# A fused two-layer trunk: shorter top-16 searches in the routing, three prefetches placed apart, one activation placed earlier

## What was changed

- The second search of the routing (16 best of 16 x 16 sums) runs over 112 sums, 4 full rows of 16 and 12 rows of 4, instead of 256. Five short operations turn a place in this list back into its two ranks.
- For tiles 1 to 3 the first search reads the scores where they lie and writes values and places straight into their tables, in place of a copy in and two copies out for each piece. Tile 0 keeps the copies.
- The first three returned pieces of gates are asked for at entries 14, 19 and 26 of the later stream instead of all at entry 14.
- ScalarE's gelu of tile 1's dot products stands behind paired u chunk 20 (layer 0) and 23 (layer 1) instead of 22 and 24.

```diff
@@ -34,6 +34,9 @@
 CW = 256
 EPS = 1e-6
 LOWEST = -3.0e38
+FULL_A, FEW_B = 4, 4
+CANDS = FULL_A * TOPK + (TOPK - FULL_A) * FEW_B
+SHIFTED = FULL_A * TOPK // FEW_B - FULL_A
 FR = 112
 
 
@@ -97,10 +100,11 @@
 WEIGH_AT = ((46, 8), (30, 8))
 SOFT0_AT = (11, 14)
 SOFT1_AT = (27, W_PAIRS + 10)
-GELU1_AT = (22, 24)
+GELU1_AT = (20, 23)
 GATES0_END = (66, 92)
 GATES1_END = 190
 ADA_END = 24
+FETCH_AT = (14, 19, 26)
 HOT_ROW = (7, 8)
 PLACE = (1, 0, 2, 3)
 
@@ -191,6 +195,7 @@
         ident = kc[:, K_ID:K_ID + P]
         mask = kc[:, K_MASK:K_MASK + P]
         iota = kc[:, K_IOTA:K_IOTA + TOPK]
+        iota_shifted = kc[:, K_IOTA + SHIFTED:K_IOTA + SHIFTED + TOPK]
         iota_keys = kc[:, K_IOTA:K_IOTA + NK]
         one = kc[:, K_ONE:K_ONE + 1]
 
@@ -263,8 +268,10 @@
                 n, at = g * 256, 2 * g * 256
                 def cut(a, b, **dims):
                     return mem[:, a:b].rearrange("p (l k) -> p l k", **dims) if dims else mem[:, a:b]
-                self.cand = mem[:, 0:n].rearrange("p (h a b) -> p h a b", h=g, a=TOPK)
-                self.candf = cut(0, n, l=g)
+                best = cut(0, n, l=g)
+                self.candf = best[:, :, 0:CANDS]
+                self.cand_few = best[:, :, 0:FULL_A * TOPK].rearrange("p h (a b) -> p h a b", a=FULL_A)
+                self.cand_more = best[:, :, FULL_A * TOPK:CANDS].rearrange("p h (a b) -> p h a b", b=FEW_B)
                 self.pick1, self.pick2 = cut(n, 2 * n, k=TOPK), cut(0, n, k=TOPK)
                 self.stage = cut(n, n + g * NK, l=g)
                 self.tv, self.tif = cut(at, at + 256, l=LISTS), cut(at + 256, at + 512, l=LISTS)
@@ -272,6 +279,7 @@
                 self.tv4, self.ti4 = cut(at, at + k, l=g), cut(at + k, at + 2 * k, l=g).bitcast(U32)
                 self.bv4, self.bp4 = cut(at + 2 * k, at + 3 * k, l=g), cut(at + 3 * k, at + 4 * k).bitcast(U32)
                 self.ra4, self.rb4 = cut(at + 4 * k, at + 5 * k).bitcast(U32), cut(at + 5 * k, at + 6 * k).bitcast(U32)
+                self.places = cut(2 * n + 768, 2 * n + 1024, l=LISTS).bitcast(U32) if g == 2 else None
                 self.e1, self.e2 = cut(at + 6 * k, at + 7 * k), cut(at + 7 * k, at + 8 * k)
 
         in_hs = Scratch(hs[:, 1:NT, :].rearrange("p a b -> p (a b)"), 4)
@@ -422,9 +430,8 @@
                 for i, (kind, n) in enumerate(LATER):
                     if i == 2:
                         put_gates(L)
-                    if i == A_FREE + DSLOTS - 1:
-                        for b in range(G_BUFS):
-                            fetch_gates(L, b)
+                    if i in FETCH_AT:
+                        fetch_gates(L, FETCH_AT.index(i))
                     if kind == "u" and (n - W_PAIRS) % PER_G == 0 and n - W_PAIRS >= G_BUFS * PER_G:
                         fetch_gates(L, (n - W_PAIRS) // PER_G)
                     (stream_v if kind == "v" else stream_u)(L, LATER_AT[L] + i, n)
@@ -1269,7 +1276,7 @@
                 return 5 * g + 3
 
             def head_steps(g):
-                return 5 * g + 11
+                return 5 * g + 16
 
             def route_lists(L, t, i, g):
 
@@ -1277,8 +1284,18 @@
                 stage, tv, tif, tv4, ti4 = r.stage, r.tv, r.tif, r.tv4, r.ti4
                 if t != 1:
                     dve.wait_ge(s_out[L], g * i + (g + (LISTS if t else 0)))
-                me(dve.tensor_copy(stage, sc1[:, g * i:g * i + g, :] if t == 1 else sc[:, t, bass.ds(g * i, g), :]))
-                top16([stage[:, l, :] for l in range(g)], tv4, ti4)
+                if t:
+                    lists = slice(g * i, g * i + g)
+                    from_scores = sc1[:, lists, :] if t == 1 else sc[:, t, lists, :]
+                    top16([from_scores[:, l, :] for l in range(g)], [stage[:, l, :] for l in range(g)],
+                          tv[:, lists, :], r.places[:, lists, :])
+                    if lists.stop == LISTS:
+                        me(dve.tensor_copy(tif, r.places))
+                    me.sync()
+                    return
+                me(dve.tensor_copy(stage, sc[:, t, bass.ds(g * i, g), :]))
+                stages = [stage[:, l, :] for l in range(g)]
+                top16(stages, stages, tv4, ti4)
                 me(dve.tensor_copy(tv[:, bass.ds(g * i, g), :], tv4))
                 me(dve.tensor_copy(tif[:, bass.ds(g * i, g), :], ti4))
                 me.sync()
@@ -1287,23 +1304,37 @@
 
                 r, n = in_rest[t] if t else in_hs, g * TOPK
                 full = [P, g, TOPK, TOPK]
-                cand, pick1, pick2, bv4 = r.cand, r.pick1, r.pick2, r.bv4
+                pick1, pick2, bv4 = r.pick1, r.pick2, r.bv4
+                more_a, more_b = r.e1.bitcast(U32), r.e2.bitcast(U32)
                 bp4, ra4, rb4 = r.bp4, r.ra4, r.rb4
                 dense = t >= GATHERED
                 e1, e2 = ((dsel[:, t - GATHERED, c, bass.ds(n * i, n)] if dense else (r.e1, r.e2)[c]) for c in range(2))
                 by_head = r.tv.rearrange("p (h c) k -> p h c k", c=2)
                 idx_by_head = r.tif.rearrange("p (h c) k -> p h c k", c=2)
                 hh = bass.ds(g * i, g)
-                me(dve.tensor_tensor(cand, by_head[:, hh, 0, :].unsqueeze(3).to_broadcast(full),
-                                     by_head[:, hh, 1, :].unsqueeze(2).to_broadcast(full), ALU.add))
-                top16([r.candf[:, l, :] for l in range(g)], bv4, bp4.rearrange("p (l k) -> p l k", l=g))
-                me(dve.tensor_copy(bs[:, PLACE[t], hh, :], bv4))
+                for cand, rows_a, cols_b in ((r.cand_few, slice(0, FULL_A), slice(0, TOPK)),
+                                             (r.cand_more, slice(FULL_A, TOPK), slice(0, FEW_B))):
+                    part = [P, g, rows_a.stop - rows_a.start, cols_b.stop]
+                    me(dve.tensor_tensor(cand, by_head[:, hh, 0, rows_a].unsqueeze(3).to_broadcast(part),
+                                         by_head[:, hh, 1, cols_b].unsqueeze(2).to_broadcast(part), ALU.add))
+                sums = [r.candf[:, l, :] for l in range(g)]
+                top16(sums, sums, bs[:, PLACE[t], g * i:g * i + g, :] if t else bv4,
+                      bp4.rearrange("p (l k) -> p l k", l=g))
+                if t == 0:
+                    me(dve.tensor_copy(bs[:, PLACE[t], hh, :], bv4))
+                me(dve.tensor_scalar(more_a, bp4, 2, None, ALU.logical_shift_right))
                 me(dve.tensor_scalar(ra4, bp4, 4, None, ALU.logical_shift_right))
-                me(dve.tensor_scalar(rb4, bp4, TOPK - 1, None, ALU.bitwise_and))
-
-                for pick, rank in ((pick1, ra4), (pick2, rb4)):
-                    me.sync(0 if pick is pick1 else 1)
-                    me(dve.tensor_tensor(pick, iota.unsqueeze(1).to_broadcast([P, n, TOPK]),
+                me(dve.tensor_scalar(more_b, bp4, float(FULL_A * TOPK), float(TOPK - FEW_B), ALU.is_lt, ALU.mult))
+                me.sync(1)
+                me(dve.scalar_tensor_tensor(ra4, ra4, float(SHIFTED), more_a, ALU.add, ALU.max))
+                me.sync(1)
+                me(dve.tensor_scalar(more_b, more_b, float(FEW_B - 1), None, ALU.add))
+                me.sync()
+                me(dve.tensor_tensor(rb4, bp4, more_b, ALU.bitwise_and))
+
+                for pick, rank, steps in ((pick1, ra4, iota_shifted), (pick2, rb4, iota)):
+                    me.sync(1)
+                    me(dve.tensor_tensor(pick, steps.unsqueeze(1).to_broadcast([P, n, TOPK]),
                                          rank.unsqueeze(2).to_broadcast([P, n, TOPK]), ALU.is_equal))
                 for c, pick in enumerate((pick1, pick2)):
                     me.sync(1)
@@ -1365,7 +1396,7 @@
                 else:
                     route_heads(L, t, i - LISTS // 2, 2)
 
-            def top16(lists, best, where):
+            def top16(lists, rests, best, where):
 
                 def settle():
                     me.sync()
@@ -1373,15 +1404,15 @@
                 for r in range(2):
                     w = slice(8 * r, 8 * r + 8)
                     settle()
-                    for l, values in enumerate(lists):
+                    for l, values in enumerate((lists, rests)[r]):
                         me(dve.max(best[:, l, w], values))
                     settle()
-                    for l, values in enumerate(lists):
+                    for l, values in enumerate((lists, rests)[r]):
                         me(dve.max_index(where[:, l, w], best[:, l, w], values))
                     if r == 0:
                         settle()
                         for l, values in enumerate(lists):
-                            me(dve.match_replace(values, best[:, l, w], values, LOWEST))
+                            me(dve.match_replace(rests[l], best[:, l, w], values, LOWEST))
                 me.sync()
 
             def landed(q):
```

## The computation

```python
def peer(h, w_q, sub_keys, u, v):
    q = (ht @ w_q).reshape(t, PEER_HEADS, 2, PEER_HALF)
    sub_scores = jnp.einsum('thpd,hpkd->thpk', q, sub_keys)      # 128 scores per list, 16 lists per token
    s_top, i_top = lax.top_k(sub_scores, 16)
    cand_s = s_top[:, :, 0, :, None] + s_top[:, :, 1, None, :]   # 16 x 16 sums per head
    best_s, best_pos = lax.top_k(cand_s.reshape(t, 8, 256), 16)
    gates = softmax(best_s)
    # per token: act = gelu(x . u[idx]); out = sum of gates * act * v[idx]
```

## Baseline

| | before |
|---|---|
| device time, median of 3 | 3486.82 us (3478.45 to 3495.56) |
| the profiled execution: its own time / its span | 3476.23 us / 3474.4 us |
| TensorE busy | 2976.1 us (86%) |
| VectorE busy | 2192.2 us (63%) |
| GpSimd busy | 1329.0 us (38%) |
| ScalarE busy | 566.4 us (16%) |
| moved by DMA | 991.36 MB, mean 285 GB/s |
| chain that ended last | TensorE 53%, DMA 22%, VectorE 16%, issue 5% |

### Its profile

How to read it: one execution, slowest core, us unless ns; L and a number is a source line. 1 busy time by engine, 2 the same in 40 slices (tenths; PEclk the granted TensorE clock), 3 DMA queues, 4 the chain that set the end, 5 groups by cost and what they waited for, 6 DMA issues and landing times.

```text
span 3474.4 us, 33203 instructions
## 1 busy us (share of the span) xinstructions
PE 2976.1 (86%) x11580; PEld 2026.2 (58%) x11580; DVE 2192.2 (63%) x4190; ACT 566.4 (16%) x1341; POOL 1329.0 (38%) x1028
## 2 busy tenths in 40 slices
PE   8898899986578988889979988899955899878897
PEld 6446667765544655555455557578855456546543
DVE  0214889957974766376631324889699976674766
ACT  0101111114730000000022331111057100000000
POOL 0000311344874665264400000312658636664663
PEclk9999999998788999999989979999977999999998
DMA  8224568998789999799911105566987989999997
GB/s 330 73 73 169 200 228 308 377 383 328 243 324 377 396 406 378 285 404 411 372 78 66 44 25 180 219 209 225 414 300 251 342 312 411 406 402 349 405 410 298
DMA packets 261060, 991.36 MB, mean 285 GB/s; under 512 B 24752, under 2 KB 57904, under 8 KB 227376
## 3 DMA queue, kind: packets, MB, share of 16 engines
q0 software_dynamic: 147456, 536.94, 41.1%
q1 hardware_dynamic: 109856, 438.33, 33.3%
q10 hardware_dynamic: 3600, 14.18, 1.0%
HBM read 970.32 MB, written 19.04 MB: 285 GB/s over the span
## 4 chain that ended last, share of the span: by engine, by line
PE 53%; DMA 22%; DVE 16%; issue 5%; ACT 2%; POOL 1%; SPq 1%; DVEq 0%; ACTq 0%; POOLq 0%
PE psum L716 17%; PE psum L704 15%; DMA wring<-in_d 7%; PE psum L539 6%; DMA big<-in_v,idx 5%; PE psum L505 5%; DVE hs L1406 3%; DMA big<-in_u,idx 3%; DMA rows<-in_d 3%; PE psum L613 2%; DVE rows L1450 2%; PE psum L586 2%; DMA wring<-in_wstream 2%; DVE big L1396 2%; POOL big L1681 1%
## 5 line engine op out<-in xcount | busy, mean ns | idle before, releaser
L1681 POOL DMA_INDIRECT big<-in_u,idx x512 | 616.2, 1203 | 1585.8 <-DVE idx L1317 799.9
L1681 POOL DMA_INDIRECT big<-in_v,idx x512 | 712.6, 1392 | 524.1 <-DVE hs L1406 419.4
L1406 DVE SCALAR_TENSOR_TENSOR hs<-big,dots,hs 128x1024 f32<-128x1024 f32 x512 | 645.6, 1283 | 222.3 <-DMA big<-in_v,idx 220.7
L1396 DVE CUSTOM_DVE_ANT_0 big<-big,hs 128x1024 f32<-128x1024 f32 x512 | 618.6, 1224 | 245.7 <-DMA big<-in_u,idx 239.4
L704 PE MATMUL psum<-hT,wring 128*128 128x256 f32 x2752 | 632.0, 390 | 105.6 <-DMA wring<-in_d 105.6
L704 PEld LDWEIGHTS psum<-hT,wring 128*128 128x128 f32 x2752 | 536.9, 196 | 212.6 <-issue 129.4
L716 PE MATMUL psum<-wring,big 128*128 128x512 f32 x1360 | 597.8, 595 | 22.5 <-DMA wring<-in_v 18.9
L716 PEld LDWEIGHTS psum<-wring,big 128*128 128x128 f32 x1360 | 259.1, 191 | 332.1 <-issue 306.4
L922 ACT ACTIVATE big<-psum 128x512 f32<-128x512 f32 x128 | 76.4, 597 | 1612.9 <-PE psum L704 1612.8
L704 PE MATMUL psum<-hT,rows 128*128 128x256 f32 x1344 | 305.2, 386 | 38.3 <-DMA rows<-in_d 38.3
L743 PE MATMUL psum<-rows 128*128 128x128 f32 x1024 | 191.5, 364 | 158.5 <-DVE rows L1455 154.0
(11 more groups left out here) (184 smaller groups left out, 2421.5 us busy)
## 6 DMA issues: line engine op xcount, KB each, us to landing
wring<-in_wstream SPq DMA_DIRECT2D x105, 1024.0 KB, 4.9
wring<-in_d SPq DMA_DIRECT2D x86, 1024.0 KB, 8.1
wring<-in_v SPq DMA_DIRECT2D x85, 1024.0 KB, 9.4
rows<-in_v SPq DMA_DIRECT2D x43, 1024.0 KB, 9.3
rows<-in_d SPq DMA_DIRECT2D x42, 1024.0 KB, 8.0
big<-spread SPq DMA_DIRECT2D x16, 1024.0 KB, 26.8
rows<-in_wstream SPq DMA_DIRECT2D x11, 1024.0 KB, 6.8
big<-in_wfirst SPq DMA_DIRECT2D x8, 1024.0 KB, 22.3
```

The source lines that it names most:

```text
L1396: dve.tensor_tensor_reduce(buf, buf, hs[:, t, :], 1.0, 0.0, ALU.mult, ALU.add, dots[:, t, s:s + 1]).then_inc(g_used, 1)
L1406: dve.scalar_tensor_tensor(total, ring[:, q % RING, :], dots[:, t, s:s + 1], total, ALU.mult, ALU.add).then_inc(g_used, 1)
L1681: pool.indirect_dma_start(ring[:, q % RING, :], None, table, bass.IndirectOffsetOnAxis(ap=idx[:, t, s:s + 1], axis=0)).then_inc(g_got[q % ...
```

## Expected

Bounds taken: VectorE in tile 0's routing, DMA traffic while tiles 2 and 3 are routed, then TensorE's stream with its stalls. Searches 31 us less, fetches 15 more, gelu 3 less: 19 us less, 3468 us, range 3430 to 3512.

## Timing with the edit

Run time went up by 0.74%.

| | before | after |
|---|---|---|
| device time, median of 9 runs each | 3485.58 us | 3510.59 us |
| ratio, 95% interval | | 1.0074 [1.0059, 1.0089] |
| the profiled execution: its own time / its span | 3476.23 / 3474.4 us | 3510.04 / 3508.2 us |
| VectorE busy | 2192.2 us | 2118.2 us |
| TensorE busy | 2976.1 us | 2998.1 us |

One execution of the last kernel under Experiments took 9757.87 us; its median there counts all five executions and its ratio the other four, and what held that one stays open.

A forecast was written before the change was run, and what follows sets the result against it.

The forecast's parts named there:

- The searches give 31 us: Routing in both layers: shorter maximum searches save 10 us in tile 0, about 10 in layer 0, 11 in layer 1.
- For tile 0, 10 us were expected: Tile 0's routing, VectorE last: a round saves about 3.3 us, pays about 0.7; two rounds in two layers give 10 us.
- In layer 0's routing of tiles 1 to 3, 10 us were expected: Layer 0, other tiles: about 10 us less, in the same way as layer 1, since TensorE was already streaming.
- In layer 1, 11 us were expected: Layer 1, other tiles up to the gate stage: 17 us saved, about 6 return as stream bytes, leaving 11 us.
- Placing the fetches apart costs 15 us, since part of the stalls returns: Later stream, both layers: single fetches cost 25 and 11 us more; part returns as VectorE waits, so 15 us charged.
- The earlier gelu gives 3 us: Tile 1's gelu: nothing directly in layer 0, where TensorE's stream ended the layer; 3 us less in layer 1.
- The strongest way to slower, 3506 us: Each early fetch stalls 14 us, earlier gelu loads another: about 50 us more against 31 less; chance of slower 0.22.

The follow-up runs named there:

- the last kernel under Experiments: Changed kernel with gelu back behind chunks 22 and 24 and third fetch back at entry 14, second left at 19: 3467.89 us, ratio 0.9945 to the kernel before.

## Afterwards

### Why the prediction was wrong in its direction

The main cause of the 25 us loss: pieces of gates that come back from HBM (eight fetches of 1 MB in each layer) stand in the same queue ahead of the streamed chunks, and such a fetch stalls TensorE for 14 to 16 us if it meets the gathers and hardly at all if it does not. The change put two kinds of fetches into gather load. The third fetch, moved from entry 14 to entry 26 of the stream of chunks, stalls TensorE once in each layer; putting it back changed the ratio to before from 1.0032 to 0.9945. The seventh fetch of layer 0 used to go out in the pause in which gathers wait for tile 1's gelu; the earlier gelu shortened that pause from 53 to 24 us and ended it 23 us ahead of the fetch. Asking for that one fetch two chunk pairs earlier, with the gelu still early, brought the ratio from 1.0014 to 0.9958.

The prediction added up 31 us less for the searches, 15 us more for the fetches and 3 us less for the gelu: 19 us less. Taken singly, the parts measured 15 us less, 21 to 26 us more and 15 to 20 us more. The step that turned the sign is the gelu's, which was priced as a gain from VectorE's idle time alone; the other two terms were mis-sized. Point by point:

- *The searches give 31 us.* The mechanism was right, the size was twice too large: with the searches alone the kernel took 3468.55 us against 3482.48, 15 us by the ratio. Three limits stood next in line. For tile 0, 10 us were expected in two layers. In layer 0 its expert table was ready 5.1 us earlier (378.57 us instead of 383.63), as counted, but then VectorE waited 2.07 us for TensorE's output projection, and the next additions began at 384.62 instead of 387.53 us: 2.9 us are left of 5. In layer 0's routing of tiles 1 to 3, 10 us were expected. VectorE was through at 792.6 us, 28 us earlier than before, and then waited 29.19 us for the gate stage, in which the dense table of gates is built: TensorE came to that stage at 820.3 us instead of 821.6, since its own stream of chunks waits as long as before (24.8 us for u chunks, before 22.6). In layer 1, 11 us were expected: the gate stage's first operation moved from 2544.99 to 2561.90 us while the routing of the other tiles began 25.0 us later (TensorE's score chunks at 2239.40 instead of 2214.41), which is a gain of 8.1 us.
- *Placing the fetches apart costs 15 us, since part of the stalls returns.* The prediction charged 14 us for each fetch on its own in layer 0 and for one in layer 1, 36 us more than before, and took 21 us off because VectorE, further ahead, would wait for TensorE and stop gathering. Placing them apart cost 0.0060 to 0.0076 of the time, 21 to 26 us: the term was 6 to 11 us too small. What was to come back came back in layer 0: the first fetch stalled TensorE for 7.65 us, and the second, at entry 19, went out in a gather pause of 9.13 us and was free. In layer 1 the first fell into a gather pause of 21.97 us and the second met only three gathers in 12 us; both were free. The third fetch, at entry 26, was not sheltered. VectorE had caught up, the gathers ran without a pause, and TensorE stood idle for 14.24 us in layer 0 and 14.23 us in layer 1, in full. In all, TensorE's idle time at the first three fetches grew by 15.5 us (with the gelu early) or 19.9 us (with the gelu at its old place), from 20.6 and 20.5 us. The sum had no term for what follows a stall: the next chunk takes 2 to 3 us longer at a lower granted clock, once more in each layer. With only the third fetch put back to entry 14 (searches shorter, gelu at its old place) the ratio fell from 1.0032 to 0.9945.
- *The earlier gelu gives 3 us.* This is the step whose sign was wrong. It was argued from VectorE's idle 51.04 us alone; that the earlier gelu would put another fetch under gather load was named, but only as part of the strongest way to slower, and nothing was charged for it in the sum. Alone, the move costs 20 us (ratio 1.0058), and the trace of it has a stall of TensorE at 1473.12 us that the kernel before lacks. In layer 1, where the gelu moved by one chunk and not two, the seventh fetch stayed without a stall: it went out at 3209.22 us, and after a gather at 3211.63 us none was issued until 3227.45 us.
- *The strongest way to slower, 3506 us.* It named both fetches, and the time came within 5 us of it, but partly by luck, through two errors that cancel: it let the second fetch stall too, and it kept the 31 us of the searches.

The Trainium skill, "DMA: Bandwidth & Descriptors", section "Queues, rings and completion order", says that a DMA engine takes its descriptors of one ring in order and switches between the queues it has work for packet by packet. The trace agrees with both halves: a chunk behind a fetch lands after it (28 us instead of the usual 8 to 9 us), and only while gathers are in another queue; in the pause the chunk issued 6 us behind the fetch holds nothing up.

A fetch is 1 MB in pieces of 512 bytes (8 keys of 16 tokens in float32, each contiguous in HBM) beside gathered rows of 4 KB. That a turn for a small piece costs the queue as much as a turn for a large one would explain the 28 us. The profile's count of packets fits: 33152 packets have 512 bytes to 2 KB, and sixteen fetches of 2048 pieces are 32768. An estimate from the trace: 2048 such pieces, each taking turns with one row of 4 KB, are 9.4 MB, which at the 396 GB/s of a stretch with a stall is 24 us, and the chunk behind comes after that. No run here changed the size of the pieces, so this stays argued.

### What to carry to other kernels

An engine's pause can shelter a transfer: before closing it, look which requests go out in it, and move them with it. A prefetch that shares a queue with a steady stream costs the stream what it takes under the load of that moment, so its place is to be chosen by the load on the other queues; here it was enough that the fetch went out 2.5 to 4.5 us before the gathers resumed. And where work is taken off an engine, look at each place for what is ready next: here nearly half of tile 0's saving in layer 0 and nearly all of 28 us ahead of layer 0's gate stage were given back as new waits, and only where the engine was last by more than the saving (layer 1) did most of it arrive.

### What the runs showed of the hardware that was not expected

- After a stall TensorE is slow for one more chunk. The u chunks after the stalls at 1412.61 and 1484.71 us took 9.58 and 8.66 us, against 6.91 us in steady flow. The granted clock, a mean of time at 2.4 and at 1.2 GHz, was 0.83 and 0.81 of full speed in the stretches of the stalls at 1174.60 and 1484.71 us; it was 0.82 from 1514 to 1523 us, while the chunk behind the second of them was multiplied, and 1.00 again from 1523 to 1537 us. What came before the fall were the 14 to 16 us in which the engine stood idle (kernel after; stretch: length, busy PE, PEld, DVE, ACT, POOL, then clock, DMA share, GB/s):

```profile
1174.00:1203.00 29.00, 14.76 (x52) 9.72 (x51) 22.00 (x36) 1.19 (x2) 22.87 (x19) 0.83 1.04 396
1485.00:1515.00 30.00, 14.22 (x49) 9.21 (x48) 19.20 (x16) 0.60 (x1) 18.41 (x16) 0.81 1.04 396
```

  Before the two u chunks TensorE stood idle for 14.34 and 15.78 us, so each stall cost about 17 us, near the 16 us that moving the gelu alone added to layer 0's stream. The DMA engines were fully busy in both stretches, mostly with gathers: 19 of 512 KB were issued in the first, 10 of the 11.5 MB that were moved.
- Three fetches at once cost TensorE little more than one alone under load in layer 0 (16.96 us idle before the change, against 14.24 us) and much less in layer 1 (3.25 us): the chunk behind them landed 30.7 us after the first fetch's issue in layer 0 and 16.9 us in layer 1. VectorE waited for the first of them (12.5 us in layer 0), and without its progress the gathers stopped by themselves: none was issued for 12.56 us in layer 0 and for 13.04 us in layer 1.
- The issue of a DMA can itself block for long where its queue is behind. The issue that follows a fetch under gather load mostly took 8 to 12 us instead of 0.34 us; three fetches together held the issuing queue for 19.66 us in layer 0 (kernel before).
